# One decoder layer with expert retrieval: the operations over all eight heads' candidates in quarters of two heads

## The chip, the cores and the metric

The kernel runs on one core of one Trainium2 chip. The metric is device time in microseconds (us) of one execution. Engines are named as in the profile: PE (TensorE), DVE (VectorE), ACT (ScalarE), POOL (GpSimd), SP (SyncE).

## The reference, cut to what matters

One layer is computed for 1024 prompt rows and 64 sample rows: three branches (convolution, HGRN2 recurrence, forgetting attention), their merge, and then PEER, a retrieval of experts. For each token row the choice of experts is:

```
q = xb @ wq                                    # 8 heads, 2 halves of 128
s = einsum('thpd,hpnd->thpn', q, keys)         # 8 x 2 x 128 scores
sv, si = top_k(s, 16)
cand = sv[:, :, 0, :, None] + sv[:, :, 1, None, :]     # 16 x 16 per head
top_s, pos = top_k(cand, 16)
eidx = take_along_axis(si0 * 128 + si1, pos)   # 128 expert numbers per row
w = softmax(top_s)
hid = <x, u[eidx]>;  act = gelu(hid) * w;  out = sum act * v[eidx]
```

u and v are tables of 16384 rows of 1024 float32 each. Every token row reads 128 rows of both.

## The kernel before

The rows are worked on in nine tiles of 128 (the ninth holds the 64 sample rows, doubled). stage_norm and stage_hgrn come first. stage_experts does the rest, in three groups g of three tiles: the trunk (attention, convolution, merge, output projection, queries and scores of a group), the choice of a tile's experts, and the experts themselves.

The experts' loop sets the beat. A **slot** is one expert for each of a tile's 128 rows: 128 slots for each of tiles 0 to 7, 64 for tile 8, 1088 in all. In a slot POOL issues an indirect DMA that gathers 128 rows of 8 KB (u beside v) into one of RING = 6 buffers (line 1927); DVE makes the dot product with u (line 2015); ACT makes gelu, the weight and the scaled v (lines 1976, 1978, 1981); PE adds the row into PSUM by eight transposing matmuls (line 1947), after which the buffer is free for POOL's next issue.

All other work is woven between the slots by hand. It is written as Python generators that yield the slot at which the next piece is due; `Pace.to(slot)` emits what is due after the slot's own instruction, on each engine's own stream. Slots from -900 to -1 hold the trunk of group 0, before any expert is fetched. The choice of tile 0 (choose_dve with t = 0) then runs alone. The choice of tile t + 1 runs in the slots of tile t, last in each slot. `choose_at(t, at)` turns a nominal place between 14 and 118 into a slot. For tiles 3 and 6 the choice must wait for the trunk of their group and is squeezed: it starts at slot 50 and slot 70 of the tile before, so that more than one nominal place falls on a slot. Nominal places 93, 95, 97, 101, 103, 105 fall for tile 6 on slots 746, 747, 748, 750, 751, 752.

A choice on DVE is: 16 times the five instructions of top16 over 128 scores (places 14 to 64), the sums cand (place 64, line 1628, 128x2048 elements), 8 times top16 over 256 candidates (places 66 to 90), and then for each of the two halves an is_equal against iota (line 1646), a product with the indices (line 1651) and a reduction (line 1654), 2048 elements per partition each. At place 107 the expert numbers idx are made (line 1659), for which POOL waits before a tile's first slot. `ch.wait()` makes DVE wait for the end of the chain's latest instruction.

Of the kernel before, what the change touches and what calls it, by code (L numbers as in the profile page):

```python
# [9 lines left out]
ALU, ACT, AX = mybir.AluOpType, mybir.ActivationFunctionType, mybir.AxisListType  # L10

P = 128
# [22 lines left out]
def after(n):  # L35

    return n + 1
# [428 lines left out]
HEADS, TOPK = 8, 16  # L466
# [159 lines left out]
def slots_to(t):  # L626

    return min(t * EXPERTS, 8 * EXPERTS + EXPERTS // 2)


def choose_at(t, at):

    first = CHOOSE.get(t, 14)
    return slots_to(max(t - 1, 0)) + first + (at - 14) * (118 - first) // 104


def stage_experts(nc, io, keep):

    with ExitStack() as ctx:
# [3 lines left out]
        xn, cand = m.sb("p_xn", [P, 2, D]), m.sb("p_cand", [P, HEADS, TOPK, TOPK])  # L643
# [6 lines left out]
        pos_f, e_f = m.sb("p_pos_f", [P, HEADS, TOPK]), m.sb("p_e_f", [P, 2, HEADS, TOPK])  # L650
        w, idx = m.sb("p_w", [P, 2, EXPERTS]), m.sb("p_idx", [P, 2, EXPERTS], U32)
        wsum, iota = m.sb("p_wsum", [P, HEADS, 1]), m.sb("p_iota", [P, TOPK])
# [9 lines left out]
        pairs = [[m.psum[:, 0:1024], m.psum[:, 1024:2048]]] + 2 * [[m.psum[:, 2048:3072], m.psum[:, 3072:4096]]]  # L662
# [934 lines left out]
        def top16(dve, ch, values, val, ind):  # L1597
            ch.wait()
            ch(dve.max(val[:, 0:8], values))
            yield  # L1600
            ch.wait()
            ch(dve.max_index(ind[:, 0:8], val[:, 0:8], values))
            yield
            ch.wait()
            ch(dve.match_replace(values, val[:, 0:8], values, -3.0e38))
            yield
            ch.wait()
            ch(dve.max(val[:, 8:16], values))
            yield
            ch.wait()  # L1610
            ch(dve.max_index(ind[:, 8:16], val[:, 8:16], values))
            yield

        def choose_dve(dve, ch, t, u):
            yield choose_at(t, 14)
            if t:
                dve.wait_ge(s_loaded, 16 * t)
            ch.wait()
            ch(dve.memset(sv[:, :, :], 0.0))
            for c in range(16):  # L1620
                if t == 0:
                    dve.wait_ge(s_part, after(c + 1))
                for n, _ in enumerate(top16(dve, ch, s[:, c, :], sv[:, c, :], si[:, c, :])):
                    yield choose_at(t, 14 + (5 * c + n + 1) * 50 // 80)
            pairs = sv[:, :, :].rearrange("p (h s) k -> p h s k", s=2)
            shape = [P, HEADS, TOPK, TOPK]
            ch.wait()
            ch(dve.tensor_tensor(cand[:, :, :, :], pairs[:, :, 0, :].unsqueeze(3).broadcast_to(shape),
                                 pairs[:, :, 1, :].unsqueeze(2).broadcast_to(shape), ALU.add))
            yield choose_at(t, 66)  # L1630
            for hd in range(HEADS):
                for n, _ in enumerate(top16(dve, ch, cand[:, hd, :, :].rearrange("p a b -> p (a b)"), top[:, hd, :], pos[:, hd, :])):
                    yield choose_at(t, 66 + (5 * hd + n + 1) * 24 // 40)
            for half in range(2):
                yield choose_at(t, 91 + 8 * half)
                ch.wait()
                if half == 0:
                    ch(dve.tensor_copy(si_f[:, :, :], si[:, :, :]))
                    ch(dve.tensor_scalar(pos2[:, :, :], pos[:, :, :], 4, None, ALU.logical_shift_right))
                else:  # L1640
                    ch(dve.tensor_scalar(pos2[:, :, :], pos[:, :, :], 15, None, ALU.bitwise_and))
                ch.wait()
                ch(dve.tensor_copy(pos_f[:, :, :], pos2[:, :, :]))
                yield choose_at(t, 93 + 8 * half)
                ch.wait()
                ch(dve.tensor_tensor(cand[:, :, :, :], pos_f[:, :, :].unsqueeze(3).broadcast_to(shape),
                                     iota[:, :].unsqueeze(1).unsqueeze(1).broadcast_to(shape), ALU.is_equal))
                yield choose_at(t, 95 + 8 * half)
                of_half = si_f[:, :, :].rearrange("p (h s) k -> p h s k", s=2)[:, :, half, :]
                ch.wait()  # L1650
                ch(dve.tensor_tensor(cand[:, :, :, :], cand[:, :, :, :], of_half.unsqueeze(2).broadcast_to(shape), ALU.mult))
                yield choose_at(t, 97 + 8 * half)
                ch.wait()
                ch(dve.tensor_reduce(e_f[:, half, :, :], cand[:, :, :, :], AX.X, ALU.add))
            yield choose_at(t, 107)
            ch.wait()
            ch(dve.scalar_tensor_tensor(e_f[:, 0, :, :], e_f[:, 0, :, :], float(P), e_f[:, 1, :, :], ALU.mult, ALU.add))
            ch.wait()
            dve.tensor_copy(idx[:, u, :].rearrange("p (h k) -> p h k", h=HEADS), e_f[:, 0, :, :]).then_inc(idx_ok, 1)
            wv = w[:, u, :].rearrange("p (h k) -> p h k", h=HEADS)  # L1660
            dve.tensor_tensor(wv, top[:, :, :], top[:, :, 0:1].broadcast_to([P, HEADS, TOPK]), ALU.subtract).then_inc(wd_ok, 1)
            yield choose_at(t, 113)
            dve.wait_ge(we_ok, after(t + 1))
            dve.tensor_reduce(wsum[:, :, :], wv, AX.X, ALU.add).then_inc(w_ok, 1)
            dve.wait_ge(w_ok, after(3 * t + 1))
            dve.reciprocal(wsum[:, :, :], wsum[:, :, :]).then_inc(w_ok, 1)
            dve.wait_ge(w_ok, after(3 * t + 2))
            dve.tensor_tensor(wv, wv, wsum[:, :, :].broadcast_to([P, HEADS, TOPK]), ALU.mult).then_inc(w_ok, 1)
            if t == 8:

                dve.wait_ge(idx_ok, after(t + 1))
                dve.wait_ge(w_ok, after(3 * t + 3))
                for x in (idx, w):
                    dve.tensor_copy(x[NS:P, u, 0:EXPERTS // 2], x[NS:P, u, EXPERTS // 2:EXPERTS]).then_inc(halved, 1)
# [313 lines left out]
        def _(dve):  # L1988
            ch, t_ch, c_ch, g_ch = Chain(dve, link), Chain(dve, t_link), Chain(dve, c_link), Chain(dve, idx_tmp)
            first = [Pace(fox_dve(dve, FOX0)), Pace(units_dve(dve, t_ch, PLANS[0])), Pace(conv_dve(dve, c_ch, PLANS[0])), Pace(rest_dve(dve, PLANS[0]))]  # L1990
            for at in range(START, 0):
                for x in first:
                    x.to(at)
            Pace(choose_dve(dve, ch, 0, 0)).to(EXPERTS)
            dve.wait_ge(zeroed, after(1))
            dve.wait_ge(s_stored[0], after(16 * 8))
# [11 lines left out]
            for t, u, n, slots in tiles():  # L2008
                work = ends + trunk + ([Pace(choose_dve(dve, ch, t + 1, 1 - u))] if t < 8 else [])
                dve.wait_ge(xnb_loaded[u], 16 * (t // 2 + 1))  # L2010
                for c in range(slots):
                    at = slots_to(t) + c
                    g = at % RING
                    dve.wait_ge(row_loaded[g], 16 * (at // RING + 1))
                    dve.tensor_tensor_reduce(out=ring[:, g, 0:D], in0=ring[:, g, 0:D], in1=xn[:, u, :], scale=1.0, scalar=0.0,  # L2015
                                             op0=ALU.mult, op1=ALU.add, accum_out=hid[:, g:g + 1]).then_inc(dot_ok, 1)
                    for x in work:
                        x.to(at)
                ends = [Pace(finish_dve(dve, t, u, n))]
# [120 lines left out]
```

## Time and profile before

| | |
|---|---|
| median of 3 runs | 4639.39 us (4613.4 to 4644.55) |
| the profiled execution | 4631.82 us, of which the span of instructions 4628.8 us |
| DVE busy | 2619.4 us (57%) |
| PE busy | 3646.6 us (79%) |
| slots | from 1094 us (first issue) to the end |
| slots of tiles 0 to 5 | 1100 to 3788 us, 768 slots |
| slots of tiles 6 and 7 | 3788 to 4444 us, 256 slots |

The profile is of one execution. Its own time lies between the runs' lowest and their median. The 1100 us before the first slot have almost no traffic of experts; from there on the DMA share is what to look at beside the engines.

### The profile page before, as it was taken

What the parts mean: (1) busy time and instruction counts of PE and PEld (TensorE: products, weight loads), DVE (VectorE), ACT (ScalarE), POOL (GpSimd) and SP (SyncE); (2) the same over time, 40 slices, a digit from 0 to 9 for tenths busy, and PEclk for the clock granted to TensorE, in tenths of its full rate; (3) what the DMA queues carried; (4) which work ended last, traced back from release to release, by engine and by line L of the source; (5) the groups of instructions that cost most, each with busy time, mean ns of one, the idle gap of its engine ahead of it and who ended that gap; (6) DMA issues with size and microseconds to landing.
All of it is one profiled execution on the core that took longest, in us unless ns stands there. A gap on an engine that the chain in (4) does not pass through costs nothing.

```text
span 4628.8 us, 54190 instructions
## 1 busy us (share of the span) xinstructions
PE 3646.6 (79%) x19165; PEld 2770.8 (60%) x19165; DVE 2619.4 (57%) x5586; ACT 2381.7 (51%) x4295; POOL 1405.1 (30%) x1160
## 2 busy tenths in 40 slices
PE   7999799994788998776777778798878666666666
PEld 5666576663676666754555566566666555555555
DVE  3565345125667775634674555498542666756744
ACT  3222211013877454754555576656473566666665
POOL 0000000002233232424444323333331445555554
PEclk9999899997999999887888889999888666666666
DMA  2000222346889999989999988999998999999998
GB/s 78 28 28 28 94 83 87 105 122 249 313 331 381 354 369 345 416 342 364 366 342 381 354 336 294 353 411 386 364 413 287 391 389 418 416 420 419 418 406 334
DMA packets 293641, 1390.11 MB, mean 300 GB/s; under 512 B 35112, under 2 KB 100328, under 8 KB 153094
## 3 DMA queue, kind: packets, MB, share of 16 engines
q0 software_dynamic: 158720, 1143.02, 62.1%
q1 hardware_dynamic: 134669, 243.89, 15.2%
q8 instruction: 139, 2.28, 0.2%
q14 instruction: 113, 0.92, 0.1%
HBM read 1353.22 MB, written 33.95 MB: 300 GB/s over the span
## 4 chain that ended last, share of the span: by engine, by line
PE 39%; DMA 24%; ACT 11%; DVE 10%; issue 3%; POOL 1%; SPq 1%; ACTq 0%; DVEq 0%; POOLq 0%
DMA p_ring<-in_peer_uv,p_idx 17%; PE psum L1947 10%; PE psum L1309 7%; DVE p_ring L2015 4%; PE psum L1388 4%; ACT p_ring L1981 4%; PE psum L1313 3%; DMA t_w<-in_w_query 3%; PE psum L929 3%; PE psum L1354 2%; ACT L1976 1%; DVE group L1541 1%; DMA group<-in_x_all 1%; ACT p_act_w L1978 1%; PE psum L944 1%
## 5 line engine op out<-in xcount | busy, mean ns | idle before, releaser
L1927 POOL DMA_INDIRECT p_ring<-in_peer_uv,p_idx x1088 | 1332.9, 1225 | 2574.9 <-PE psum L1947 1901.9
L1947 PE MATMUL psum<-ident,p_ring 128*128 128x128 f32 x8704 | 1485.7, 329 | 773.5 <-ACT p_ring L1981 773.2
L1947 PEld LDWEIGHTS psum<-ident,p_ring 128*128 128x128 f32 x8704 | 1237.3, 171 | 1054.7 <-ACT p_ring L1981 969.2
L2015 DVE CUSTOM_DVE_ANT_0 p_ring<-p_ring,p_xn 128x1024 f32<-128x1024 f32 x1088 | 1324.5, 1220 | 860.3 <-DMA p_ring<-in_peer_uv,p_idx 859.4
L1981 ACT ACTIVATE p_ring<-p_ring,p_act_w 128x1024 f32<-128x1024 f32 x1088 | 1249.7, 1149 | 35.5
L1976 ACT ACTIVATE p_gl<-p_hid 128x1 f32<-128x1 f32 x1088 | 217.0, 199 | 998.8 <-DVE p_hid L2015 997.2
L1309 PE MATMUL psum<-group,t_w 128*128 128x384 f32 (+1 forms) x1344 | 443.0, 473 | 0.2 <-DMA t_w<-in_w_conv 0.2
L1978 ACT ACTIVATE p_act_w<-p_gl,p_w 128x1 f32<-128x1 f32 x1088 | 320.5, 295 | 35.3
L1388 PE MATMUL psum<-group,t_w 128*128 128x384 f32 (+1 forms) x768 | 280.3, 509 | 61.4 <-DMA t_w<-in_w_query 60.2
L1309 PEld LDWEIGHTS psum<-group,t_w 128*128 128x128 f32 x1344 | 246.9, 192 | 125.9 <-issue 5.3
L1388 PEld LDWEIGHTS psum<-group,t_w 128*128 128x128 f32 x768 | 150.3, 208 | 137.7 <-DMA t_w<-in_w_query 63.6
L94 PE MATMUL psum<-group,h_w 128*128 128x384 f32 (+1 forms) x576 | 185.4, 485 | 20.3 <-DMA h_w<-in_w_hgrn 20.3
L1313 PE MATMUL psum<-group,t_w 128*128 128x384 f32 (+1 forms) x576 | 190.0, 472 | 0.0
L94 PEld LDWEIGHTS psum<-group,h_w 128*128 128x128 f32 x576 | 112.7, 197 | 92.5 <-issue 30.8
L1541 DVE SCALAR_TENSOR_TENSOR group<-group,c_taps 128x256 f32<-128x256 f32 (+1 forms) x360 | 148.9, 458 | 2.7
L1912 POOL MEMSET c_mean_w<- 128x128 f32 x1 | 0.2, 204 | 463.1 <-POOLq L86 463.1
L1313 PEld LDWEIGHTS psum<-group,t_w 128*128 128x128 f32 x576 | 106.2, 192 | 55.7 <-issue 1.8
L1472 ACT ACTIVATE t_tmp<-psum 128x384 f32<-128x384 f32 (+1 forms) x48 | 22.6, 471 | 202.8 <-PE psum L1388 202.8
L1406 ACT ACTIVATE t_tmp<-psum 128x384 f32<-128x384 f32 (+1 forms) x72 | 33.7, 467 | 165.1 <-PE psum L1309 165.0
L1761 POOL DMA_INDIRECT t_tmp<-in_cache_lfT,g_idx x64 | 71.4, 1115 | 119.8 <-DVE t_tmp L1869 93.2
L1976 ACT ACT_TABLE_LOAD x75 | 96.2, 1283 | 8.9 <-DVE p_hid L2015 7.6
L1354 PE MATMUL psum<-t_w,group 128*128 128x128 f32 (+1 forms) x768 | 100.1, 283 | 0.0
(315 smaller groups left out, 4025.0 us busy)
## 6 DMA issues: line engine op xcount, KB each, us to landing
t_w<-in_w_merge SPq DMA_DIRECT2D x72, 768.0 KB, 8.3
t_w<-in_w_query SPq DMA_DIRECT2D x48, 576.0 KB, 7.7
p_ring<-in_peer_uv,p_idx POOLq DMA_INDIRECT x1088, 9.6
group<-in_cache_kT SPq DMA_DIRECT2D x64, 256.0 KB, 7.0
group<-in_cache_v SPq DMA_DIRECT2D x64, 256.0 KB, 3.5
t_w<-in_w_conv SPq DMA_DIRECT2D x24, 512.0 KB, 7.7
t_w<-in_w_outs SPq DMA_DIRECT2D x24, 512.0 KB, 7.8
t_w<-in_w_fox SPq DMA_DIRECT2D x24, 512.0 KB, 21.4
```

The costliest lines, as they stand in the source:

```text
L94: last = pe.matmul(banks[c][:, 0:n], weights[:, k * P:(k + 1) * P], xT[c][:, k, 0:n], start=(k == 0), stop=(k == KD - 1))
L1309: last = pe.matmul(gate[:, 0:n], wst[k % 3][:, first * P:(first + 1) * P], xT[g][:, c, :], start=(c == 0), stop=(c == 7))
L1313: last = pe.matmul(value[:, 0:n], wst[k % 3][:, (c - 8) * P:(c - 7) * P], branch[g][:, 4 * plan.parts[unit.n][1] + c - 8, :], start=(c == ...
L1354: last = pe.matmul(banks[g][cc % 4][0:nj, j * P:(j + 1) * P], merged[g][:, kk, j * P:j * P + nj], wst[k % 3][:, kk * P:(kk + 1) * P], star ...
L1388: last = pe.matmul(banks[g][c % 2][:, 0:n], wst[k % 3][:, kk * P:(kk + 1) * P], xnT[g][:, kk, 0:n], start=(kk == 0), stop=(kk == KD - 1))
L1541: ch(dve.scalar_tensor_tensor(out, win[:, j:j + wide] if wide != DT else win[:, :, j:j + DT], taps[:, i, j:j + 1], part, ALU.mult, ALU.add))
L1927: pool.indirect_dma_start(ring[:, at % RING, :], None, io["peer_uv"], bass.IndirectOffsetOnAxis(ap=idx[:, u, c:c + 1], axis=0)).then_inc(r ...
L1947: last = pe.matmul(acc[u][:, k * P:(k + 1) * P], ring[:, at % RING, D + k * P:D + (k + 1) * P], ident[:, :], start=(c == 0 and k % 4 == 0) ...
L1976: act.activation(gl[:, g:g + 1], hid[:, g:g + 1], ACT.Gelu).then_inc(gl_ok, 1)
L1978: act.activation(act_w[:, g:g + 1], gl[:, g:g + 1], ACT.Copy, scale=w[:, u, c:c + 1]).then_inc(act_ok, 1)
L1981: act.activation(ring[:, g, D:2 * D], ring[:, g, D:2 * D], ACT.Copy, scale=act_w[:, g:g + 1]).then_inc(v_ok, 1)
L2015: dve.tensor_tensor_reduce(out=ring[:, g, 0:D], in0=ring[:, g, 0:D], in1=xn[:, u, :], scale=1.0, scalar=0.0, op0=ALU.mult, op1=ALU.add, ac ...
```

## The change

The seven operations over all eight heads' candidates (the sums, and per half is_equal, product and reduction) are each made in four quarters of two heads, 512 elements per partition. The quarters of the sums stand at nominal places 64 (two) and 65 (two) in place of 64. Each half's three operations stand together for a quarter at places 93, 94, 95 and 96 (101 to 104 for the second half), in place of one whole operation at 93, 95 and 97 (101, 103, 105). Every quarter operation waits for the chain as the whole one did. All else stays in its place.

```
-            shape = [P, HEADS, TOPK, TOPK]
-            ch.wait()
-            ch(dve.tensor_tensor(cand[:, :, :, :], pairs[:, :, 0, :].unsqueeze(3).broadcast_to(shape),
-                                 pairs[:, :, 1, :].unsqueeze(2).broadcast_to(shape), ALU.add))
+            quarters = [slice(2 * x, 2 * x + 2) for x in range(4)]
+            shape = [P, 2, TOPK, TOPK]
+            for x, hs in enumerate(quarters):
+                yield choose_at(t, 64 + x // 2)
+                ch.wait()
+                ch(dve.tensor_tensor(cand[:, hs], pairs[:, hs, 0, :].unsqueeze(3).broadcast_to(shape),
+                                     pairs[:, hs, 1, :].unsqueeze(2).broadcast_to(shape), ALU.add))
...
-                yield choose_at(t, 93 + 8 * half)
-                ch.wait()
-                ch(dve.tensor_tensor(cand[:, :, :, :], pos_f[:, :, :].unsqueeze(3).broadcast_to(shape),
-                                     iota[:, :].unsqueeze(1).unsqueeze(1).broadcast_to(shape), ALU.is_equal))
-                yield choose_at(t, 95 + 8 * half)
                 of_half = si_f[:, :, :].rearrange("p (h s) k -> p h s k", s=2)[:, :, half, :]
-                ch.wait()
-                ch(dve.tensor_tensor(cand[:, :, :, :], cand[:, :, :, :], of_half.unsqueeze(2).broadcast_to(shape), ALU.mult))
-                yield choose_at(t, 97 + 8 * half)
-                ch.wait()
-                ch(dve.tensor_reduce(e_f[:, half, :, :], cand[:, :, :, :], AX.X, ALU.add))
+                for x, hs in enumerate(quarters):
+                    yield choose_at(t, 93 + 8 * half + x)
+                    ch.wait()
+                    ch(dve.tensor_tensor(cand[:, hs], pos_f[:, hs].unsqueeze(3).broadcast_to(shape),
+                                         iota[:, :].unsqueeze(1).unsqueeze(1).broadcast_to(shape), ALU.is_equal))
+                    ch.wait()
+                    ch(dve.tensor_tensor(cand[:, hs], cand[:, hs], of_half[:, hs].unsqueeze(2).broadcast_to(shape), ALU.mult))
+                    ch.wait()
+                    ch(dve.tensor_reduce(e_f[:, half, hs, :], cand[:, hs], AX.X, ALU.add))
```

## Rows read from the trace of the kernel before

**Rows 1.** The page's slices: 40 equal parts of the span, tenths busy.

```profile
DVE  3565345125667775634674555498542666756744
...
DMA  2000222346889999989999988999998999999998
```

**Rows 2.** Waits over the whole span: us in total, times, longest.

```profile
POOL p_ring L1927 <- PE psum L1947: 1901.9, 898, 18.7
DVE p_ring L2015 <- DMA p_ring<-in_peer_uv,p_idx: 859.4, 601, 12.1
POOL p_ring L1927 <- DVE p_idx L1659: 594.2, 1, 594.2
```

**Rows 3.** Stretches: choice of tile 0, tiles 0 to 5, tiles 6 and 7.

```profile
core 0: us, PE busy (x) PEld busy (x) DVE busy (x) ACT busy (x) POOL busy (x), PEclk, DMA share, GB/s
1054.00:1100.00 46.00, 0.00 (x0) 0.00 (x0) 39.04 (x90) 0.31 (x1) 4.82 (x5) 0.52 0.33 110
1100.00:3788.00 2688.00, 2131.84 (x11980) 1643.88 (x11980) 1615.40 (x3659) 1608.86 (x2874) 946.62 (x831) 0.88 0.93 360
3788.00:4444.00 656.00, 446.93 (x2072) 361.10 (x2072) 431.96 (x941) 434.51 (x787) 365.45 (x256) 0.64 1.01 418
```

**Rows 4.** DVE's groups by form, whole span: busy us, mean ns of one.

```profile
L1651 DVE TENSOR_TENSOR p_cand<-p_cand,p_si_f 128x2048 f32<-128x2048 f32 x18 | 41.2, 2289 | 0.1
...
L1654 DVE TENSOR_REDUCE p_e_f<-p_cand 128x128 f32<-128x2048 f32 x18 | 41.0, 2280 | 0.1
...
L392 DVE TENSOR_TENSOR h_qk<-h_b 128x512 f32<-128x512 f32 x12 | 8.2, 685 | 0.0
```

**Rows 5.** Timeline of DVE alone in the choice of tile 0: start us, us.

```profile
1085.33 2.29 DVE L1646 TENSOR_TENSOR p_cand<-p_pos_f,p_iota 128x2048 f32<-128x2048 f32 x1
1087.66 2.29 DVE L1651 TENSOR_TENSOR p_cand<-p_cand,p_si_f 128x2048 f32<-128x2048 f32 x1
```

**Rows 6.** Timeline of DVE in tile 6's slots, choice of tile 7.

```profile
4026.21 1.23 DVE L2015 CUSTOM_DVE_ANT_0 p_ring<-p_ring,p_xn 128x1024 f32<-128x1024 f32 x1 [1.36 <-DMA p_ring<-in_peer_uv,p_idx]
...
4028.69 1.23 DVE L2015 CUSTOM_DVE_ANT_0 p_ring<-p_ring,p_xn 128x1024 f32<-128x1024 f32 x1 [1.25 <-DMA p_ring<-in_peer_uv,p_idx]
...
4029.84 2.29 DVE L1646 TENSOR_TENSOR p_cand<-p_pos_f,p_iota 128x2048 f32<-128x2048 f32 x1
4032.04 1.22 DVE L2015 CUSTOM_DVE_ANT_0 p_ring<-p_ring,p_xn 128x1024 f32<-128x1024 f32 x1
...
4033.67 1.22 DVE L2015 CUSTOM_DVE_ANT_0 p_ring<-p_ring,p_xn 128x1024 f32<-128x1024 f32 x1 [0.40 <-DMA p_ring<-in_peer_uv,p_idx]
```

**Rows 7.** Stretches around the six operations after place 91; columns as Rows 3.

```profile
1426.00:1462.00 36.00, 29.49 (x178) 23.04 (x177) 27.81 (x39) 26.48 (x51) 16.38 (x13) 0.95 0.95 370
...
2355.00:2405.00 50.00, 37.58 (x213) 26.52 (x212) 37.33 (x57) 25.16 (x44) 23.61 (x21) 0.83 0.96 354
2808.00:2866.00 58.00, 42.37 (x270) 34.69 (x269) 38.07 (x55) 40.59 (x66) 21.10 (x17) 0.88 0.88 337
...
4026.00:4064.00 38.00, 24.74 (x120) 20.41 (x119) 32.01 (x39) 23.37 (x45) 20.53 (x15) 0.65 1.00 414
```

**Rows 8.** Stretches in tile 5's slots, choice of tile 6; columns as in Rows 3.

```profile
3690.00:3720.00 30.00, 18.32 (x84) 14.92 (x85) 28.92 (x77) 16.74 (x31) 13.34 (x11) 0.61 1.00 400
3720.00:3750.00 30.00, 17.49 (x87) 14.11 (x86) 29.69 (x47) 17.99 (x33) 16.72 (x11) 0.67 0.97 362
```

**Rows 9.** Timeline of DVE in tile 5's slots.

```profile
3689.78 1.23 DVE L2015 CUSTOM_DVE_ANT_0 p_ring<-p_ring,p_xn 128x1024 f32<-128x1024 f32 x1 [0.24 <-DMA p_ring<-in_peer_uv,p_idx]
...
3724.28 1.21 DVE L2015 CUSTOM_DVE_ANT_0 p_ring<-p_ring,p_xn 128x1024 f32<-128x1024 f32 x1
...
3750.94 1.22 DVE L2015 CUSTOM_DVE_ANT_0 p_ring<-p_ring,p_xn 128x1024 f32<-128x1024 f32 x1
...
3764.59 1.23 DVE L2015 CUSTOM_DVE_ANT_0 p_ring<-p_ring,p_xn 128x1024 f32<-128x1024 f32 x1 [3.11 <-DMA p_ring<-in_peer_uv,p_idx]
```

## The prediction

> **What bounds the kernel now.** I read the slices first, then the waits, then stretches by stage, and last the slots around the operations that change. In the slices the reader is to see that DVE's busy share hovers between 4 and 7 tenths in the slots' part while the DMA share stands at 8 to 9 tenths or more from the eleventh slice on [rows 1]. The waits say who waits in the slots: POOL waits 1901.9 us for PE to free a buffer, which is the ring of six being full, and DVE waits 859.4 us in 601 pieces for rows to land [rows 2]. So in general DVE waits for the gather and not the gather for DVE. The stretches make it finer [rows 3]. In tiles 6 and 7 the DMA share is 1.01 at 418 GB/s: the transfers are the bound there, and DVE is busy 66% of the time. In tiles 0 to 5 the share is 0.93: mostly the bound, with 7% of 2688 us, some 190 us, lost to other things, PE's trunk work among them (PE busy 79%). The choice of tile 0 is a stage of its own: 39.04 of 46 us are DVE's, the DMA share is 0.33, and POOL waits for its result alone, in one wait of 594.2 us that ends when line 1659 has made the indices [rows 2, 3].
>
> **What one quarter costs.** Whole operations take 2289 and 2280 ns for 2048 elements; the nearest form with a quarter of the elements is 128x512 at 685 ns, the same kind of float32 operation from SBUF to SBUF [rows 4]. Four of those make 2740 ns. A held operation starts 2.33 us after the one before it, which took 2.29 us [rows 5], so holding costs 0.04 us each time. A quarter is then 0.685 + 0.04 = 0.725 us, four are 2.90 us, the whole is 2.33 us, and the split costs 0.57 us. The trace has no reduction of 512 elements with 32 results; I take 685 ns for it too, since the reduction of 2048 is within 10 ns of the product. Seven operations per choice make 7 x 0.57 = **4.0 us of DVE time more per tile**, 36 us in nine tiles. Bounds from rows: if the fixed part were nothing, 0 (that contradicts 4 x 685 against 2289); the rows leave no room above 0.6 us per operation.
>
> At this step the Trainium skill speaks two ways. Its page "VectorE: DVE Perf Modes", section "The TRN2 errata — SBUF-src ops pay a fixed extra latency per instruction", has a table with a fixed term of 58 cycles for an SBUF operation, and beside it a measured one of about 150. By the table three more instructions per operation would cost 3 x 60 ns, an estimate of 1.3 us per tile and 11 us in all, instead of 36. The rows side with the other figure: (4 x 685 - 2289) / 3 is 150 ns. The same page's "Rules for kernel authors" says to minimize the count of chained operations, which speaks against this change; how much it costs here depends on the cover, below.
>
> **Tile 0's choice: nothing covers it.** The operations run back to back and the indices come at their end, so the whole 4.0 us are added before the first gather. Every later slot moves with it. This is the surest term: **+4.0 us**.
>
> **Tiles 6 and 7 of the slots (choices of tiles 7 and 8): the ring covers it.** The pace is 2.48 us per slot (4026.21 to 4028.69). With a whole operation a slot takes 1.15 us from the dot's start and 2.20 us to the next dot, 3.35 us in all: DVE falls behind by 0.87 us, and the next slot, which has only the dot, takes 1.63 us, 0.40 of it waiting for the row, so that it has caught up [rows 6]. With three quarters a slot takes 1.15 + 3 x 0.725 - 0.09 (the dot isn't held) = 3.24 us, 0.76 us too much, and now four such slots follow each other: DVE is 3.0 us behind at their end instead of at most 0.9. What is queued behind is the next dots; then ACT's gelu, PE's adding and POOL's issue come later by as much. Does the ring bear 3.0 us? The rows of tile 5 say so. There DVE fell behind from slot 732 (3689.78) to slot 744 (3724.28), 34.5 us for 12 slots that take 29.8 at the pace, a lag of 4.7 us [rows 9], and in the 30 us in which most of it built up the DMA share was still 1.00, at 400 GB/s [rows 8]. The buffers in flight are the cover; it ends at some 4 to 5 us. So 0 us here, and 0 as well for the choices of tiles 2 and 5, whose stretches show shares of 1.01 and more like the one printed for tile 7 (four such stretches) [rows 7].
>
> **The choice of tile 6: no cover left.** It is squeezed: DVE is busy 29.69 of 30 us from 3720 to 3750, and the DMA share falls to 0.97 and 362 GB/s [rows 8]. Slots 732 to 759 took 74.8 us against 67.0 at the pace, and only at the end did DVE wait for a row again (3.11 us) [rows 9]. The ring has been drained there by DVE, so what DVE is given more comes out whole: all seven operations lie in this stretch, **+4.0 us** (bounds 0 and 4.0; I take the upper, as the rows show DVE without idle time).
>
> **The choices of tiles 1, 3 and 4: in between.** Their stretches have shares of 0.95, 0.96 and 0.88 [rows 7]: the transfers idle at times, for reasons other than DVE's busy share (28 of 36, 37 of 50 and 38 of 58 us). Here the lag can meet the trunk: DVE's trunk work of the next slot stands behind the quarters, and PE's trunk matmuls wait for it. From below, the isolated lag of 0.87 us behind each whole operation goes away, up to 7 x 0.87 = 6 us per tile if it was all exposed; from above the full 4.0 us are exposed. I take a quarter of 4.0 us, 1.0 us for each tile, near nothing since DVE has a quarter of its time free in all three: **+3.0 us**.
>
> **The sum** is 4.0 + 4.0 + 3.0 = 11.0 us. Nothing is taken away: no DMA, no instruction of another engine, no buffer. Against the profiled execution this gives 4631.8 + 11.0 = 4642.8 us. That execution was 7.6 us below the median of the three runs; the middle of all four times is 4635.6, and with 11.0 it is **4646 us**.
>
> **Rivals.** *First, the cover doesn't count at all.* Every microsecond of DVE's is exposed, because slots in tiles 0 to 5 are coupled from engine to engine: 36 us, 4672 us. For it speaks the share of 0.93, against it DVE's 859.4 us of waits for rows [rows 2]. *Second, the ring drains in each half.* If what the ring bears is under 3.0 us and over 0.9, the four slots in a row cost their lag whole, where the alternating ones cost none: 16 halves x 3.0 us, and tile 0's 4.0, 52 us, 4688 us; it decides from the point where the DMA share drops in the eight stretches. Rows 8 with 9 speak against it, as they show 4.7 us of lag at full traffic; it is the one way that I see to over 1%. *Third, tile 0's term alone, or less.* Tile 6's squeeze recovers in the slots after 753 (3750.94), and the smoother order at places 64 and 65 gives back a little: between -5 and +4 us, 4631 to 4640 us. *Fourth, a real gain:* whole operations held trunk work up by 0.87 us each, 63 x 0.87 = 55 us at most, and the quarters free it. But the quarters come as groups of 2.1 us, almost as long as the 2.2 of before, and more of them, so hardly anything of that can come.
>
> **How the numbers follow.** One per cent, 46 us, is about what a measurement of this kernel can tell from no change; the runs of before spread over 31 us themselves. Chances: forecast (5 to 20 us more) 0.60; third rival 0.20; first 0.12; second 0.05; fourth 0.03. The range takes in the forecast, the third and the first with the spread of runs at the lower end: 4620 to 4676. Faster by over 1% is the fourth with a little for what I don't see, 0.04; slower by over 1% the second and the far end of the first, 0.07; within 1% 0.89.
>
> **What would show it.** In the changed kernel's profile: 252 operations of 512 elements at about 685 ns in place of 63; DVE busy up by about 28 us (the 0.04 of holding isn't busy time); the first indirect issue 4.0 us later after the last query matmuls; slots with quarters at 3.24 us, and the wait for the row gone in four slots running and back in the fifth or sixth; the DMA share of tiles 6 and 7 still 1.0. I am wrong if their DMA share drops (the second rival), if the stretch of tile 6's choice isn't longer, or if a reduction of 512 costs other than 685 ns.

## The result and the profile after

Twenty runs of each kernel: 4642.93 us median after the change (4615.68 to 4663.05) against 4623.32 us before (4611.1 to 4646.14). The ratio on record is 1.0037 with a 95% interval of 1.0019 to 1.0054, so the change costs 17 us (9 to 25); the two medians by themselves lie 20 us apart. The forecast was 11 us more, 4646 us, and within 1%.

The profiled execution of the changed kernel took 4631.0 us, hardly other than that of before. One execution doesn't carry a difference of 17 us in a kernel whose runs differ by 35 to 47 us; what its rows do carry is the price of each place.

The slices, as in [rows 1]:

```profile
DVE  3565345125668675634664556499543676756744
...
DMA  2000222346889999989989987899999999999998
```

The waits of the whole span, as in [rows 2], and the stretches by stage, as in [rows 3]:

```profile
POOL p_ring L1929 <- PE psum L1949: 1928.0, 903, 17.3
...
DVE p_ring L2017 <- DMA p_ring<-in_peer_uv,p_idx: 813.3, 579, 12.3
POOL p_ring L1929 <- DVE p_idx L1661: 596.4, 1, 596.4
```

```profile
1054.00:1104.00 50.00, 0.00 (x0) 0.00 (x0) 42.48 (x109) 0.31 (x1) 5.18 (x6) 0.50 0.31 105
1104.00:3792.00 2688.00, 2135.38 (x11977) 1644.28 (x11978) 1632.61 (x3784) 1606.92 (x2873) 925.25 (x831) 0.88 0.94 360
3792.00:4448.00 656.00, 447.31 (x2076) 361.32 (x2075) 437.28 (x982) 435.11 (x788) 355.85 (x257) 0.64 1.01 418
```

The bound is where it was: DMA share 1.01 at 418 GB/s in tiles 6 and 7. DVE has more to do (2645.9 us busy over the span against 2619.4), and its wait for rows went down from 859.4 to 813.3 us, by more than the 36 us that the split adds: in this one execution at least as much waiting went as work came.

DVE's groups by form, as in [rows 4] (mean ns behind the busy us):

```profile
L1654 DVE TENSOR_TENSOR p_cand<-p_cand,p_si_f 128x512 f32<-128x512 f32 x72 | 49.8, 692 | 2.5
L1651 DVE TENSOR_TENSOR p_cand<-p_pos_f,p_iota 128x512 f32<-128x512 f32 x72 | 49.7, 690 | 0.5
L1656 DVE TENSOR_REDUCE p_e_f<-p_cand 128x32 f32<-128x512 f32 x72 | 49.4, 686 | 2.5
...
L1631 DVE TENSOR_TENSOR p_cand<-p_sv 128x512 f32<-128x512 f32 x36 | 24.8, 690 | 0.8
```

686 to 692 ns where 685 was taken, the reduction among them.

**Tile 0's choice**, timeline of DVE, as in [rows 5]; the first row groups the four quarters of the sums:

```profile
1054.21 2.87 DVE L1631 TENSOR_TENSOR p_cand<-p_sv 128x512 f32<-128x512 f32 x4
...
1093.64 0.69 DVE L1651 TENSOR_TENSOR p_cand<-p_pos_f,p_iota 128x512 f32<-128x512 f32 x1
1094.36 0.69 DVE L1654 TENSOR_TENSOR p_cand<-p_cand,p_si_f 128x512 f32<-128x512 f32 x1
1095.09 0.69 DVE L1656 TENSOR_REDUCE p_e_f<-p_cand 128x32 f32<-128x512 f32 x1
1095.81 0.29 DVE L1659 SCALAR_TENSOR_TENSOR p_e_f<-p_e_f 128x128 f32<-128x128 f32 x1
1096.13 0.23 DVE L1661 CAST p_idx<-p_e_f 128x128 uint32<-128x128 f32 x1
```

From the start of the sums to the cast that POOL waits for it is 1096.13 - 1054.21 = 41.92 us. Before, the same two instructions started at 1054.72 and 1092.63, 37.91 us apart. The difference is 4.0 us, the term of the forecast. It repeats in the traces of the experiments below: 37.9 us in all eight traces where tile 0's choice is made whole and in one piece, 41.9 in both with quarters. POOL's first issue came 3.5 us later (1097.30 against 1093.79), since the chain happened to start 0.5 us earlier. Held quarters (each waits for the end of the one before) follow each other every 0.725 us.

**Tile 7's choice**, in tile 6's slots, as in [rows 6]: the dots (a slot's first instruction) of a first half:

```profile
4031.27 1.23 DVE L2017 CUSTOM_DVE_ANT_0 p_ring<-p_ring,p_xn 128x1024 f32<-128x1024 f32 x1 [1.25 <-DMA p_ring<-in_peer_uv,p_idx]
...
4034.48 1.22 DVE L2017 CUSTOM_DVE_ANT_0 p_ring<-p_ring,p_xn 128x1024 f32<-128x1024 f32 x1
...
4044.05 1.22 DVE L2017 CUSTOM_DVE_ANT_0 p_ring<-p_ring,p_xn 128x1024 f32<-128x1024 f32 x1
...
4045.19 1.22 DVE L2017 CUSTOM_DVE_ANT_0 p_ring<-p_ring,p_xn 128x1024 f32<-128x1024 f32 x1
...
4046.34 1.22 DVE L2017 CUSTOM_DVE_ANT_0 p_ring<-p_ring,p_xn 128x1024 f32<-128x1024 f32 x1
...
4048.64 1.23 DVE L2017 CUSTOM_DVE_ANT_0 p_ring<-p_ring,p_xn 128x1024 f32<-128x1024 f32 x1 [0.68 <-DMA p_ring<-in_peer_uv,p_idx]
```

A slot takes 3.21 us, then 3.19. After four, DVE is 12.78 - 4 x 2.48 = 2.9 us behind. The next rows are there, since DVE takes two dots without a wait (1.14 and 1.15 us), and the eighth dot of the group waits for a row again; the forecast had the wait back in the fifth or sixth. The same stretch by engines, and the 15 us behind it:

```profile
4033.00:4047.00 14.00, 8.66 (x36) 6.66 (x34) 13.73 (x23) 7.78 (x15) 6.00 (x6) 0.50 1.01 411
...
4045.00:4060.00 15.00, 9.34 (x53) 7.79 (x51) 12.24 (x23) 9.89 (x20) 7.11 (x7) 0.73 1.00 385
```

The DMA share stays at 1.01 and 1.00. The lag was nearly borne: the rate was slightly lower during it (411 GB/s against 418) and lower still just behind it (385), which the share doesn't show.

**Tile 6's squeezed choice**, as in [rows 8]:

```profile
3690.00:3720.00 30.00, 17.93 (x81) 14.42 (x82) 28.80 (x78) 16.70 (x31) 12.44 (x11) 0.60 0.99 396
3720.00:3753.00 33.00, 18.84 (x88) 16.08 (x87) 32.01 (x65) 16.23 (x30) 10.76 (x10) 0.66 0.92 343
```

DVE is busy 32.01 of 33 us, and the transfers fall to 0.92 and 343 GB/s, from 0.97 and 362 in the second of the rows before.

### The profile page after: what moved, and what is told of

It reads as the page before. It is cut to its first block, busy times and chain, and to the rows that moved or that the text cites. A ratio compares the mean times of both kernels' runs of the same rounds, so it can differ in the third digit from the quotient of the medians.

```text
span 4629.3 us, 54379 instructions
## 1 busy us (share of the span) xinstructions
PE 3647.8 (79%) x19165; PEld 2770.5 (60%) x19165; DVE 2645.9 (57%) x5775; ACT 2381.0 (51%) x4295; POOL 1372.0 (30%) x1160
## 4 chain that ended last, share of the span: by engine, by line
PE 40%; DMA 22%; DVE 11%; ACT 11%; issue 3%; POOL 1%; SPq 1%; ACTq 0%; DVEq 0%; POOLq 0%
DMA p_ring<-in_peer_uv,p_idx 16%; PE psum L1949 11%; PE psum L1309 7%; DVE p_ring L2017 5%; PE psum L1388 4%; ACT p_ring L1983 4%; PE psum L1313 3%; DMA t_w<-in_w_query 3%; PE psum L929 3%; PE psum L1354 2%; ACT L1978 1%; DVE group L1541 1%; PE psum L1819 1%; DMA group<-in_x_all 1%; ACT p_act_w L1980 1%
## 5 line engine op out<-in xcount | busy, mean ns | idle before, releaser
L1929 POOL DMA_INDIRECT p_ring<-in_peer_uv,p_idx x1088 | 1305.2, 1200 | 2604.6 <-PE psum L1949 1928.0
L2017 DVE CUSTOM_DVE_ANT_0 p_ring<-p_ring,p_xn 128x1024 f32<-128x1024 f32 x1088 | 1324.4, 1220 | 814.0 <-DMA p_ring<-in_peer_uv,p_idx 813.3
L1309 PE MATMUL psum<-group,t_w 128*128 128x384 f32 (+1 forms) x1344 | 445.0, 475 | 8.8 <-DMA t_w<-in_w_conv 8.8
L1388 PE MATMUL psum<-group,t_w 128*128 128x384 f32 (+1 forms) x768 | 269.3, 492 | 51.9 <-DMA t_w<-in_w_query 50.7
L1313 PE MATMUL psum<-group,t_w 128*128 128x384 f32 (+1 forms) x576 | 188.5, 469 | 0.0
```

What stands on the lines that cost most here:

```text
L1309: last = pe.matmul(gate[:, 0:n], wst[k % 3][:, first * P:(first + 1) * P], xT[g][:, c, :], start=(c == 0), stop=(c == 7))
L1313: last = pe.matmul(value[:, 0:n], wst[k % 3][:, (c - 8) * P:(c - 7) * P], branch[g][:, 4 * plan.parts[unit.n][1] + c - 8, :], start=(c == ...
L1388: last = pe.matmul(banks[g][c % 2][:, 0:n], wst[k % 3][:, kk * P:(kk + 1) * P], xnT[g][:, kk, 0:n], start=(kk == 0), stop=(kk == KD - 1))
L1929: pool.indirect_dma_start(ring[:, at % RING, :], None, io["peer_uv"], bass.IndirectOffsetOnAxis(ap=idx[:, u, c:c + 1], axis=0)).then_inc(r ...
```

## The experiments

Each ratio, with its 95% interval, is the one on record for 12 executions of the experiment against 23 to 35 of the kernel before on the same chip. Experiments 1 to 4, 5 to 8, and 9 and 10 are three such sets, on three chips. The ratios aren't those of the plain medians, which differ from them by up to 0.0013 (the ninth: 0.9965). The differences in us are these ratios of 4628 us. "Spread", "row" and "whole" below mean: a half's quarters two slots apart, in four slots in a row, and not split. The kernel before counts as whole and is itself spread (93, 95, 97).

**1. The two uncovered choices whole again.**

```
+            whole = t in (0, 6)
+            per = HEADS if whole else 2
```

> Quarters for the choices of tiles 1 to 5, 7 and 8; whole operations for tiles 0 and 6. My theory (only tile 0's choice and tile 6's squeezed one are uncovered, 4.0 us each, the others cost 1 us in three tiles): +3 us against the kernel before, ratio 1.001; the first dot product at the time of before; tiles 6 and 7 of the slots keep a DMA share of 1.0. First rival (everything exposed): 7 x 4.0 = +28 us, ratio 1.006. Second rival (the ring drains in each half): 14 x 3.0 = +42 us, 1.009.

Measured: 1.0009 (0.9992 to 1.0026), +4 us (-4 to 12). Against the changed kernel's 17 us, taking two of nine choices back gives 13 us less; from the two intervals I estimate a margin of 11 us on that difference. The first rival's 28 us are outside (its 1.006 lies above the interval), the second's 42 too.

**2. Eighths in the seven covered choices.**

```
+            per = HEADS if whole else 1
...
+                    yield choose_at(t, 93 + 8 * half if whole else 93 + 8 * half + 4 * x // len(parts))
```

> As the last, but the seven covered choices in eighths of one head, two eighths in a slot: six operations of 256 elements in each of four slots. By the 128x256 rows near 0.42 us and 0.04 of holding, an operation is 0.46 us, the slot 3.84 us, the lag after four slots 5.4 us, and DVE's time per tile 9.5 us above whole operations. My theory: the lag is just above the 4 to 5 us that the ring bears, so in tiles 6 and 7 of the slots some 1 us is lost per half and with the rest +5 to +15 us in all, ratio 1.001 to 1.003. First rival: 7 x 9.5 = +66 us, 1.014. Second rival: 14 x 5.4 = +76 us, 1.016.

Measured: 1.003 (1.0013 to 1.0046), +14 us (6 to 21) for 7 x 9.5 = 66 us of added DVE time. A fifth of it is exposed. This is the clearest sign that most of DVE's added time is covered in these tiles, and also that it isn't free: the lag of 5.4 us (5.2 by the starts of the dots) is above what is borne.

**3. Eighths in the choices of tiles 0 and 6 alone.**

```
+            whole = t not in (0, 6)
+            per = HEADS if whole else 1
```

> Eighths for the choices of tiles 0 and 6 alone, whole operations elsewhere. My theory: both are uncovered, so the first dot product comes 9.5 us later than before, and the stretch of tile 6's choice is 9.5 us longer: +19 us, ratio 1.004. If tile 6's stretch recovers (third rival): +10 us. First rival: the same +19 us.

Measured: 1.0028 (1.001 to 1.0046), +13 us (5 to 21) for 2 x 9.5 = 19 us of added time. In the trace both terms are there. DVE in the choice of tile 0 (the first row groups six of the eight eighths of the sums that lie in the window):

```profile
1056.12 2.72 DVE L1634 TENSOR_TENSOR p_cand<-p_sv 128x256 f32<-128x256 f32 x6
...
1103.37 0.23 DVE L1668 CAST p_idx<-p_e_f 128x128 uint32<-128x128 f32 x1
```

47.25 us from the sums to the cast, 9.3 more than before. And the stretch of tile 6's choice, with the transfers down to 283 GB/s from 3720 to 3760 us:

```profile
3674.00:3720.00 46.00, 29.14 (x130) 23.17 (x128) 43.77 (x124) 26.91 (x49) 19.31 (x16) 0.61 0.97 377
3720.00:3760.00 40.00, 18.38 (x85) 16.15 (x85) 35.65 (x81) 20.34 (x37) 10.68 (x11) 0.63 0.77 283
```

**4. Quarters spread, tiles 0 and 6 whole.**

```
-                    yield choose_at(t, 93 + 8 * half + x)
+                    yield choose_at(t, 93 + 8 * half if whole else 92 + 8 * half + 2 * x)
```

> As the first of this set (whole for tiles 0 and 6), but the quarters of a half two slots apart (nominal places 92, 94, 96, 98 and 100, 102, 104, 106), so that a slot with only the dot follows each and the lag never adds up: at most 0.8 us in place of 3.0. My theory: nothing changes against the first of this set, as the ring bears 3.0 us: +0 to +3 us against before. Second rival: this one keeps the time of before while the first loses 42 us.

Measured: 0.9985 (0.997 to 1.0), -7 us (-14 to 0), where the first experiment had +4. 42 us are out. The two intervals overlap, so the 11 us between the two kernels aren't shown; the table below has spread quarters 3 us cheaper at one place and 2 us dearer at another.

**5. Where the cover ends.**

```
+                    for _ in range({(7, 1): 2, (8, 1): 4}.get((t, half), 1)):
+                        ch.wait()
+                        ch(dve.tensor_tensor(cand[:, hs], ... iota ..., ALU.is_equal))
```

> Where does the ring's cover end? Quarters for the choices of tiles 7 and 8 alone, whole operations elsewhere; in each second half the is_equal of a quarter is made twice (tile 7) and four times (tile 8), the same result each time. Slots with quarters then take 3.24 us in the first halves, 3.96 and 5.4 us in the second ones, and the lag after four such slots is 3.0, 3.0, 5.9 and 11.7 us. My theory (the ring bears 4 to 5 us and all above is lost): 0, 0, some 1.5 and some 7 us by which the later slots are moved for good. Second rival (it bears under 3): 2 to 3 us for each first half, 5 and 11 for the second ones.

Not timed against the kernel before; it is read by its trace. Stretches of its one trace: the first and the second half of tile 7's choice, then for tile 8's the first half, the second half, and what follows:

```profile
4036.00:4054.00 18.00, 12.07 (x51) 9.67 (x50) 16.43 (x30) 10.69 (x21) 7.65 (x6) 0.50 1.00 403
4054.00:4076.00 22.00, 11.72 (x63) 10.02 (x61) 19.64 (x32) 12.12 (x23) 10.52 (x8) 0.66 0.99 389
4366.00:4380.00 14.00, 8.97 (x38) 6.96 (x37) 12.94 (x21) 7.84 (x14) 5.74 (x5) 0.50 1.02 422
...
4388.00:4410.00 22.00, 8.09 (x40) 6.41 (x40) 21.32 (x33) 6.67 (x13) 5.48 (x6) 0.60 0.85 327
4410.00:4430.00 20.00, 12.68 (x69) 11.34 (x70) 12.72 (x28) 17.22 (x31) 9.06 (x8) 0.67 0.85 330
```

The share holds at lags of 3.0 us and nearly at 5.9 (0.99, 389 GB/s), and breaks at 11.7 (0.85, 327 GB/s). By the starts of the dots (table below) 3.2 us were lost in tile 7's choice and 8.8 in tile 8's. If the first halves lost nothing, 11.7 - 8.8 = 2.9 and 5.9 - 3.2 = 2.7 us are what the ring bore. The second experiment gives another estimate: 2.8 and 3.2 us lost for two lags of 5.4 each, which is 3.8 to 4.0 us borne if both halves lost alike. So it bears some 3 to 4 us, under the 4 to 5 us of the forecast and not far above the 3.0 us of the change.

**6. Lag without added work.**

```
-                yield choose_at(t, 95 + 8 * half)
+                yield choose_at(t, 94 + 8 * half)
...
-                yield choose_at(t, 97 + 8 * half)
+                yield choose_at(t, 95 + 8 * half)
```

> The kernel before with its whole operations moved to nominal places 93, 94, 95 and 101, 102, 103, so that they follow each other slot by slot: no work is added, but the lag adds up to 2.6 us per half. If the covered choices lose by the lag (what the offsets of the first set hint at for tiles 3 and 4, near 3 us each with quarters in a row and near 0 with quarters spread): +5 to +8 us against before, ratio 1.001 to 1.002. If they lose by the added work, or not at all: 0 us, 1.000.

Measured: 1.0003 (0.9982 to 1.0025). It separates nothing by time: 0 and 8 us both lie inside. Its trace does, at two places (below).

**7. The first indices early.** For tile 0, heads 0 and 1 go through top16, the six operations and the cast before the other six heads; POOL starts on them.

```
+                if t == 0:
+                    pool.wait_ge(early, after(1))
...
+                    if at == RING:
+                        pool.wait_ge(idx_ok, after(1))
```

> The kernel before (whole operations), but the choice of tile 0 makes the indices of heads 0 and 1 first, from their top16 to the cast, then the other six heads; POOL waits for the first indices alone before its first six issues. If the uncovered choice of tile 0 is a stage of its own, the landing of the first rows (5.7 us) now lies beside DVE's work: some 2 us more of DVE's time in small operations, 5.9 us of waiting saved and faster slots until the ring is in step: the first dot 3 to 4 us earlier and slot 10 some 6 to 10 us earlier, ratio 0.998 to 0.999. If the gain is given back in the slots, where transfers are the bound: 1.000.

Measured: 1.0007 (0.9986 to 1.0027): no gain that these runs can tell. POOL's timeline shows the plan carried out and what came of it:

```profile
1069.95 1.08 POOL L1958 DMA_INDIRECT p_ring<-in_peer_uv,p_idx  x1 [569.22 <-DVE p_idx L1656]
...
1105.46 1.66 POOL L1958 DMA_INDIRECT p_ring<-in_peer_uv,p_idx  x1 [28.21 <-PE psum L1978]
```

The first issue is 24 us earlier, six rows lie ready, and the sixth dot started 8.3 us earlier than in the kernel before. Then the seventh has to wait for the whole way of a new row:

```profile
1111.77 1.23 DVE L2046 CUSTOM_DVE_ANT_0 p_ring<-p_ring,p_xn 128x1024 f32<-128x1024 f32 x1 [5.46 <-DMA p_ring<-in_peer_uv,p_idx]
```

At slot 10 the dot started 1.4 us earlier than before, 2.6 us if both traces are counted from the start of the sums, where 6 to 10 us were forecast. A full ring is worth what it holds once, and most of that is paid back when it has to be filled again under the pace of the transfers.

**8. Spread quarters in all nine choices.** As the fourth, with `whole = False`.

> Quarters for all nine choices, at the nominal places of the spread kernel (92, 94, 96, 98 and 100, 102, 104, 106). The changed kernel's +17 us is, by the theory as it stands, 8 us for tiles 0 and 6 (4.0 each, which this one keeps, as it can't be spread there) and 6 to 9 us for four slots in a row in the covered choices, which this one doesn't have: +8 us against before, ratio 1.002. First rival (added work counts, not lag): as the changed kernel, 1.004. If all of it was lag: 1.000.

Measured: 1.0012 (0.9993 to 1.0032), +6 us (-3 to +15). The forecast of +8 lies inside, and so does nothing at all; the changed kernel's interval (9 to 25) overlaps with it too, so the rivals aren't separated.

**9 and 10. The squeezed choices stretched**, with whole operations (9) and with the spread quarters of the fourth (10). The indices of tile 6 are still there eight slots before they are needed.

```
-    return slots_to(max(t - 1, 0)) + first + (at - 14) * (118 - first) // 104
+    last = 126 if t in CHOOSE and at > 14 else 118
+    return slots_to(max(t - 1, 0)) + first + (at - 14) * (last - first) // 104
```

> The kernel before, with the squeezed choices of tiles 3 and 6 stretched by eight slots at their end (the indices of tile 6 at slot 760 in place of 752, the weights at 763 in place of 755; all operations whole). Between slots 730 and 775 the nine kernels so far took 121 to 122 us with whole operations, 127 with quarters and 131 with eighths, against 112 at the pace of 2.48 us. If that stretch is bound by DVE for want of slots: 5 to 8 us shorter there, 114 to 117 us, ratio 0.998 to 0.999. If something else takes its time there: 121 us and 1.000.

> The spread kernel (quarters two slots apart, tiles 0 and 6 whole) with the same stretch. By the cover's theory the spread quarters are free, so this is as the last: 114 to 117 us between slots 730 and 775, ratio 0.998 to 0.999. If the spread kernel's 0.9985 against before was a gain of its own by the shorter bursts, the two add up: 0.996 to 0.997.

Measured: 0.9978 (0.9954 to 1.0001), -10 us, for the first; 1.0007 (0.9985 to 1.0029) for the second. The stretch of tile 6's choice in the ninth kernel, with DVE as busy as before but the transfers at full share:

```profile
3672.00:3720.00 48.00, 31.87 (x151) 25.71 (x150) 44.77 (x124) 30.73 (x56) 27.19 (x19) 0.64 1.01 419
3720.00:3750.00 30.00, 19.52 (x92) 16.13 (x91) 29.76 (x45) 19.01 (x36) 16.51 (x11) 0.61 1.00 406
3750.00:3790.00 40.00, 24.13 (x125) 20.04 (x124) 20.80 (x38) 28.54 (x50) 16.03 (x16) 0.71 1.00 400
```

1.00 and 406 GB/s where [rows 8] has 0.97 and 362. It is the fastest version measured, at the edge of what is told from no change. The tenth, whose trace shows nearly the same gain in the same stretch, isn't faster over its runs. Its interval overlaps with the ninth's; 3 us of the difference are the price of its spread quarters in tile 1's choice (below), the rest is unexplained. It also means that the 7 us of the fourth kernel aren't to be taken for a gain of the spread quarters.

**The price of each place, over all twelve traces.** The start of the dot of one slot to that of another, in us, worked out from the rows of line 2015 (2016, 2017, ... in the other kernels). Slots 86 to 116 hold the choice of tile 1 from place 86 on, 470 to 500 that of tile 4, 730 to 775 that of tile 6, 857 to 885 and 984 to 1015 those of tiles 7 and 8.

```
kernel                        86-116   470-500  730-775  857-885  984-1015
before                          94.1     105.9    122.1     70.7      78.1
3 (eighths in 0, 6)             94.1     106.1    131.3     70.1      77.9
7 (early, whole)                94.1     106.2    121.3     70.4      78.8
9 (stretched, whole)            94.1     105.5    116.6     71.0      78.0
5 (lag steps in 7, 8)           94.1     105.7    121.6     73.9      86.9
4 (spread; 0, 6 whole)          97.2     105.7    121.6     70.7      78.6
8 (spread, all)                 96.5     105.8    127.4     69.6      78.2
10 (4, stretched)               97.2     106.1    117.7     70.9      78.4
changed kernel (row)            95.2     109.0    126.7     71.9      79.2
1 (row; 0, 6 whole)             95.2     108.9    121.5     71.9      77.8
2 (eighths, row; 0, 6 whole)    96.4     110.1    120.6     73.5      81.3
6 (whole, row)                  92.8     109.0    121.7     71.6      78.0
```

The column of tile 6 has three levels: 120.6 to 122.1 with whole operations, 126.7 and 127.4 with quarters, 131.3 with eighths, and below them 116.6 and 117.7 with eight slots more. The differences last: from slot 730 to slot 857 the two kernels with quarters are still 3.6 and 4.2 us behind the kernel before, the one with eighths 8.7.

The column of tile 4 is the place that I had wrong by the most. All kernels with pieces in a row have 108.9 to 110.1, all others 105.5 to 106.2: 3 us for the lag, and with whole operations in a row (the sixth, no work added) the same 3 us.

The column of tile 1 says something else. It starts and ends at these dots in the kernel before, and then in the fourth:

```profile
1400.49 1.21 DVE L2015 CUSTOM_DVE_ANT_0 p_ring<-p_ring,p_xn 128x1024 f32<-128x1024 f32 x1
...
1494.59 1.22 DVE L2015 CUSTOM_DVE_ANT_0 p_ring<-p_ring,p_xn 128x1024 f32<-128x1024 f32 x1
```

```profile
1401.84 1.21 DVE L2024 CUSTOM_DVE_ANT_0 p_ring<-p_ring,p_xn 128x1024 f32<-128x1024 f32 x1
...
1499.06 1.22 DVE L2024 CUSTOM_DVE_ANT_0 p_ring<-p_ring,p_xn 128x1024 f32<-128x1024 f32 x1
```

All five kernels with whole operations in their old places have 94.1 us there, both with quarters in a row 95.2. Against whole operations in their old places, quarters in a row cost 1.1 us and eighths 2.3; whole operations in a row gain 1.3 us; and spread quarters cost the most, 2.4 to 3.1 us. These differences are unchanged at slot 140. So neither the added work nor the lag alone gives the order at both places: where the trunk's work shares the slots, it matters on which slots the pieces fall. Why isn't shown.

## Why the prediction was right, and where its terms were off

**The split's price, 4.0 us of DVE time per tile.** Right: quarters of 686 to 692 ns every 0.725 us, and 41.92 against 37.91 us in the choice of tile 0. The fixed term shown is (4 x 690 - 2287) / 3 = 158 ns. The table with 58 cycles in the Trainium skill's page "VectorE: DVE Perf Modes", section "The TRN2 errata — SBUF-src ops pay a fixed extra latency per instruction", would have given an estimate of 1.3 us per tile; the trace decides for the page's other figure, about 150 cycles. The prediction compared that 1.3 us with 4.0 us, of which 0.8 are the time of holding; like for like it is 1.3 against 3.2.

**Tile 0 and tile 6, 4.0 us each.** Right in mechanism. Tile 0's is shown by the rows above; tile 6's measured 4.6 and 5.3 us with quarters (126.7 and 127.4 against 122.1 before) and 9.1 with eighths, for 4.0 and 9.5, where kernels with whole operations differ among themselves by 1.5 us. The third rival, that the stretch recovers, is out for it, as most of the differences (3.6, 4.2 and 8.7 us) are still there at slot 857. By time, the third experiment bounds both terms together: 13 us of the 19 that the eighths add, 5 to 21. With both whole again, the first experiment stands at +4 us where the changed kernel has +17.

**The covered choices.** The ring does cover, as argued; the second experiment shows it with 14 us for 66 us of added work. Mis-sized was what it bears, 4 to 5 us in the prediction. I read 4 to 5 us out of a stretch in which the DMA share was still 1.00 while its rate had already fallen from 418 to 400 GB/s; the rate was the finer sign. The fifth experiment gives about 3 us, the second nearly 4. So the choice of tile 7 wasn't quite free, for which I had 0: 71.6 to 71.9 us in the three kernels with a row of whole operations or quarters, 69.6 to 71.0 in the seven with neither a row nor a longer lag, some 1 us. For tile 8 the changed kernel has 79.2 us, but the first, with the same quarters there, 77.8, next to the 77.9 to 78.8 of kernels without a row: no price is shown.

**The choices of tiles 1, 3 and 4, 1.0 us each.** Tile 1's was right in size, 1.1 us, but the reason given for it (a quarter of the added work shows) isn't borne out: the same added work costs 2.4 to 3.1 us when it is spread, and a gain of 1.3 us comes from moving whole operations alone. The size is luck. For tile 4 1.0 us was too little, it is 3 us, and the cause is another one than the added work that I priced: the row of four slots. Whole operations in a row cost the same there, spread quarters nothing. Of what the prediction weighed, that the lag meets the trunk was the right part for this place. Why 3 us of lag, which tiles 7 and 8 bear nearly, cost 3 us here isn't settled; in the kernel before, the DMA share of that stretch (2788 to 2894 us) is 0.84, so the transfers alone don't set the pace. For tile 3 kernels with the same whole operations differ by more than the term (109 to 120 us for slots 345 to 372), and nothing can be said.

**The sum.** 4.0 for tile 0, some 5 for tile 6, 3 for tile 4, 1 each for tiles 1 and 7 make some 14 us, within the 9 to 25 measured, with tiles 2, 3, 5 and 8 left open. The forecast of 11 us was inside too, and 0.37% is small beside 1%. That the time itself, 4646 us for 4643, came out so close is luck: the starting point was 12 us too high (4635.6 from four executions, where twenty have a median of 4623.3), and the median of the changed kernel lies 20 us above that in place of 11.

**The rivals.** Everything exposed (36 us) and the drained ring (52 us) are excluded by the interval of the result itself. So is the third (-5 to +4 us). The real gain is excluded by its sign.

## What to carry to other kernels

An operation that is split costs its fixed part once more per piece (0.15 us of busy time and 0.04 of holding on DVE here), and whether that shows depends on the place: pay it where another resource sets the pace and a queue lies between, not in a prologue or a squeezed stretch. What the queue bears is a lag and not a sum of work, here 3 to 4 us. Where other work shares the slots, no rule of placing came out: pieces with an empty slot between them were 3 us cheaper than pieces in a row at one place and 1.3 to 2 us dearer at another, so each placing has to be read from the trace. And the same stretch tells where time is to be had: giving the squeezed choice eight more slots took 4 to 5 us out of it in two traces, though only one of the two kernels was faster, at the edge of what is told from no change.

## What the runs showed that I had not expected

Single executions of this kernel differ at fixed places by far more than the change is worth, whichever version runs. Slots 518 to 540 took 79.3 to 81.6 us in five of the twelve traces (the one before is one of them) and 84.5 to 92.1 in the other seven. In the changed kernel the difference is one stall, in its waits from 2986 to 3012 us:

```profile
DVE group L1519 <- PE psum L1316: 12.3, 1, 12.3
PEld psum L1309 <- DMA t_w<-in_w_conv: 9.1, 1, 9.1
PE psum L1309 <- DMA t_w<-in_w_conv: 8.8, 1, 8.8
```

PE waits 9 us for a weight block of the trunk to land, and DVE, which has the trunk's next piece ahead of the next dot, stands for 12.3 us with rows ready. That one wait is worth two thirds of what the whole change costs. It doesn't need the change: the fifth kernel, which is as before up to tile 6, has it too. But whether the change makes it more frequent is open. The long form, slot 524 at 11 to 14 us where it takes 4 to 5 otherwise, is in five of the six traces with split operations in the choices of tiles 1 to 5, and in one of the six with whole ones. Twelve single traces don't decide it, and part of the 17 us may lie here.
